# Expert outputs summed onto the tokens by zero-one matmuls in PSUM, in place of a store to DRAM and a gather

## Chip, cores and metric

One core of one Trainium2 chip runs the whole program. The metric is the device time of one execution in microseconds (us); three runs of the kernel before gave a median of 1221.73 us. PE is the matrix engine (TensorE), DVE the vector engine, ACT the scalar engine, POOL is GpSimd, SP only issues DMAs.

## What is computed

Two transformer blocks on 256 tokens of width 1024. The change touches only the last step of the second block, a mixture of experts: of 32 experts, in 4 groups of 8, each token takes the group with the highest logit and in it the two best experts, weighted by a softmax over the two times the group's probability. Everything is fp32.

```python
def hierarchical_moe(h, ...):
    ...
    top_v, top_i = lax.top_k(e_in, TOP_K)                      # TOP_K = 2
    w_top = jax.nn.softmax(top_v, axis=-1) * g_w
    expert_id = g_sel[:, None] * EXPERTS_PER_GROUP + top_i
    combine = jnp.sum(jax.nn.one_hot(expert_id, N_EXPERTS) * w_top[..., None], axis=1)
    hg = jnp.einsum('td,edf->tef', t, w_gate)                  # 1024 -> 256
    hu = jnp.einsum('td,edf->tef', t, w_up)                    # 1024 -> 256
    act = jax.nn.silu(hg) * hu * combine[:, :, None]
    y = jnp.einsum('tef,efd->td', act, w_down)                 # 256 -> 1024

# second_block ends with
h = h + hierarchical_moe(rms_norm_2(h, norm_moe[i]), ...)
return rms_norm_2(h, norm_final)
```

## The kernel before

Up to the experts the program is a sequence of matmul stages whose fp32 weights stream from DRAM in 112 units of 1 MB; each is split into a rounded high part (ACT, L571) and the rest (POOL, L514), and each product is three single-pass fp32r matmuls. The change leaves all that alone.

**Routing.** DVE computes for every token its two experts (`first_of`), and PE counts with 0/1 matrices how many tokens each expert has and which of 512 slots a (token, choice) pair gets, sorted by expert: `posf` holds, per token on its partition, the slots of first and second choice for both token tiles (4 columns). PE then gathers the normalised tokens into slot order by matmuls with a 0/1 matrix (`xg`, L2279 and L2280, eight column blocks), and ACT copies them to `xs` (L885). `tile_rows` gives each expert a window of TS = 64 slots: `start` is the first slot of the window, `dest` the row of a DRAM tensor for every slot and half of the output, far out of range where the slot is not this expert's. `overflow` (DVE, L1676 to L1705) finds up to 7 further windows for experts with more than 64 tokens; PE computes their positions (`od`, L2282 to L2290).

**Tiles.** There are 39 tiles, 32 experts (`e`) and 7 overflow windows (`o`); all 39 are computed, also an empty overflow window, whose weights are not loaded. SP streams three 1 MB units per expert (gate/up in two halves, then down) into a ring of 13 buffers, waiting for the engine that last used a buffer. For tile j:

- POOL `window(j)` copies 64 slots of `xs` to `xw` (L532).
- PE `gate_up(j)`: 16 fp32 matmuls (L2317; the trace has two records for each) in the order part 0, part 1. Gate goes to partitions 0 to 63 of bank j % 2, up to partitions 64 to 127: the two column halves of the array. After half of part 1 come the two transposes of tile j - 1 (`act_transposed`, L2304), into bank 2 + j % 2.
- ACT `silu(j)` (L891), DVE `gate(j)` (L1668) multiplies by up; after the transposes DVE `act_copy(j)` copies them to `aT` (L1674).
- PE `down(j - 1)` follows `gate_up(j)`: 4 fp32 matmuls (L2331) give 64 rows of 1024 columns, as two halves on partitions 0 to 63 and 64 to 127 of bank 4 + j % 2.
- ACT `y_copy` (L897) copies them to `yb`, one of three buffers, and POOL `scatter` (L538) stores them by an indirect DMA to their slots in DRAM.

PE's order is gate_up(0), then for j = 1 to 38 gate_up(j), down(j - 1), and at the end the transposes and down of tile 38. Each engine runs its own list in order and waits on counters.

**End.** When all stores have landed, POOL gathers for each token tile the rows of its first and second choice (L556, four indirect DMAs by `posn`). DVE adds both to x with their weights W1 and W2 (L1715), ACT squares and sums (L909), DVE computes the root by Newton steps (`rstd`, L940 to L951) and scales (L1724), and ACT issues the stores of the output (L914).

## Time and profile before

| | us |
|---|---|
| median of 3 runs | 1221.73 (1219.86 to 1224.12) |
| profiled execution, its own time | 1222.16 |
| its span, first to last instruction | 1220.2 |
| PE, DVE, ACT, POOL busy | 1061.6, 587.7, 428.2, 586.1 |
| mean granted clock of PE | 0.935 of full speed |
| expert tiles, first transposes to last down | 968.7 to 1193.9 |
| rest, to the end of the span | 26.3 |

The busy times are unions over the whole span and mix stages. In a timeline, times count from the span's start; a number after x is how many records of that form are merged; what stands in brackets is the idle time of the engine before and what ended it. The start of a matmul's successor says more than its own length, since matmuls overlap. A window's row gives busy time and count for PE, its weight loads, DVE, ACT and POOL, then the granted clock (1.00 is 2.4 GHz), the busy share of the 16 DMA engines and their rate.

### The profile page before, as it was taken

What the parts mean: (1) busy time and instruction counts of PE and PEld (TensorE: products, weight loads), DVE (VectorE), ACT (ScalarE), POOL (GpSimd) and SP (SyncE); (2) the same over time, 40 slices, a digit from 0 to 9 for tenths busy, and PEclk for the clock granted to TensorE, in tenths of its full rate; (3) what the DMA queues carried; (4) which work ended last, traced back from release to release, by engine and by line L of the source; (5) the groups of instructions that cost most, each with busy time, mean ns of one, the idle gap of its engine ahead of it and who ended that gap; (6) DMA issues with size and microseconds to landing.
All of it is one profiled execution on the core that took longest, in us unless ns stands there. A gap on an engine that the chain in (4) does not pass through costs nothing.

```text
span 1220.2 us, 17979 instructions
## 1 busy us (share of the span) xinstructions
PE 1061.6 (87%) x7022; PEld 866.7 (71%) x7022; DVE 587.7 (48%) x1199; ACT 428.2 (35%) x641; POOL 586.1 (48%) x199
## 2 busy tenths in 40 slices
PE   5997999967876879999998897899985899999991
PEld 4786988967856869999976687788974655544440
DVE  6643256278556665543169986961126511111113
ACT  4543233322225445554434343254432211111111
POOL 4987633425547565564744346677640123222221
PEclk9999798988897889999999898999997899999996
DMA  7554512233334344432442225534443699999983
GB/s 270 177 207 169 173 55 85 86 104 121 114 128 138 112 164 139 138 124 85 165 146 104 70 70 200 180 138 157 154 173 158 237 414 418 417 418 418 418 355 109
DMA packets 35598, 229.05 MB, mean 188 GB/s; under 512 B 6320, under 2 KB 6320, under 8 KB 8768
## 3 DMA queue, kind: packets, MB, share of 16 engines
q1 hardware_dynamic: 30672, 220.07, 48.4%
q0 software_dynamic: 3696, 4.21, 1.1%
q10 hardware_dynamic: 1152, 3.67, 0.8%
q8 instruction: 56, 0.92, 0.3%
q14 instruction: 22, 0.18, 0.0%
HBM read 246.79 MB, written 11.27 MB: 211 GB/s over the span
## 4 chain that ended last, share of the span: by engine, by line
issue 45%; POOL 30%; PE 11%; DMA 11%; DVE 2%; POOLq 1%; ACT 0%; DVEq 0%
POOL wlo L514 30%; DMA ring<-in_experts 10%; PE ps L2317 5%; PE ps L2331 3%; DMA yg<-expert_rows,posn 0%; PE ps L2279 0%; PE ps L2280 0%; PE ps L2304 0%; PE ps L1741 0%; PE ps L1743 0%; PE ps L1742 0%; POOLq L516 0%; DVE x L1715 0%; DVE over L1700 0%; DVE mval L1698 0%
## 5 line engine op out<-in xcount | busy, mean ns | idle before, releaser
L514 POOL TENSOR_TENSOR wlo<-raw,whi 128x2048 fp32r<-128x2048 f32 x112 | 518.0, 4633 | 395.9 <-ACT whi L571 395.6
L1791 PE MATMUL ps<-xhi,whi 128*128 128x256 f32 x960 | 284.6, 296 | 12.2 <-DVE xlo L1197 7.7
L1792 PE MATMUL ps<-xhi,wlo 128*128 128x256 f32 x960 | 278.0, 290 | 0.0
L1793 PE MATMUL ps<-xlo,whi 128*128 128x256 f32 x960 | 277.5, 289 | 0.0
L571 ACT ACTIVATE whi<-raw 128x2048 fp32r<-128x2048 f32 x112 | 213.9, 1914 | 147.9 <-PE ps L1793 78.8
L1791 PEld LDWEIGHTS ps<-xhi,whi 128*128 128x128 f32 x960 | 191.2, 199 | 16.9 <-DVE xlo L1197 7.9
L1792 PEld LDWEIGHTS ps<-xhi,wlo 128*128 128x128 f32 x960 | 191.0, 199 | 1.3 <-issue 0.9
L1793 PEld LDWEIGHTS ps<-xlo,whi 128*128 128x128 f32 x960 | 190.5, 198 | 0.0
L2317 PE MATMUL ps<-ring,xw 128*64 128x256 f32 x1248 | 153.3, 386 | 8.4 <-DMA ring<-in_experts 7.2
L2317 PEld LDWEIGHTS ps<-ring,xw 128*64 128x64 f32 x1248 | 86.9, 138 | 70.0 <-issue 28.2
L1741 PE MATMUL ps<-whi,xhi 128*128 128x512 f32 (+3 forms) x298 | 116.6, 391 | 9.6 <-POOL wlo L514 7.6
L538 POOL DMA_INDIRECT expert_rows<-yb,dest x39 | 38.6, 989 | 169.3 <-ACT yb L897 169.3
L1742 PE MATMUL ps<-wlo,xhi 128*128 128x512 f32 (+3 forms) x298 | 113.7, 381 | 0.0
L1743 PE MATMUL ps<-whi,xlo 128*128 128x512 f32 (+3 forms) x298 | 113.6, 381 | 0.0
L1674 DVE COPY aT<-ps 128x128 f32<-128x128 f32 x39 | 11.4, 292 | 152.4 <-PE ps L2304 152.4
L2331 PE MATMUL ps<-ring,aT 128*64 128x512 f32 x312 | 74.1, 595 | 1.4 <-DMA ring<-in_experts 0.6
L1741 PEld LDWEIGHTS ps<-whi,xhi 128*128 128x128 f32 x298 | 57.0, 191 | 22.6 <-POOL wlo L514 7.2
L1742 PEld LDWEIGHTS ps<-wlo,xhi 128*128 128x128 f32 x298 | 57.0, 191 | 10.5 <-issue 1.0
L891 ACT ACTIVATE sg<-ps 64x256 f32<-64x256 f32 x39 | 14.7, 378 | 141.6 <-PE ps L2317 141.6
L1743 PEld LDWEIGHTS ps<-whi,xlo 128*128 128x128 f32 x298 | 56.8, 191 | 10.2
L948 DVE SCALAR_TENSOR_TENSOR stat<-stat 128x1 f32<-128x1 f32 x78 | 61.8, 815 | 2.0
L1137 DVE TENSOR_REDUCE stat<-ps 128x1 f32<-128x128 f32 (+1 forms) x36 | 11.0, 306 | 92.9 <-PE ps L1852 72.7
(451 smaller groups left out, 1464.9 us busy)
## 6 DMA issues: line engine op xcount, KB each, us to landing
ring<-in_experts SPq DMA_DIRECT2D x117, 1024.0 KB
raw<-in_weights SPq DMA_DIRECT2D x112, 1024.0 KB, 4.9
x<-in_x SPq DMA_DIRECT2D x2, 512.0 KB, 4.7
memt<-in_mem ACTq DMA_DIRECT2D x1, 1024.0 KB, 6.4
out<-xn ACTq DMA_DIRECT2D x4, 256.0 KB, 2.5
expert_rows<-yb,dest POOLq DMA_INDIRECT x39
decay<-in_decay ACTq DMA_DIRECT2D x1, 512.0 KB, 4.0
npost<-in_norm_post ACTq DMA_DIRECT2D x1, 512.0 KB, 5.7
```

The lines of the kernel that those rows point to most:

```text
L514: pool.tensor_tensor(wlo[:, j, :], raw[:, j, :], whi[:, j, :].bitcast(f32), ALU.subtract).then_inc(lo_ready, 1)
L538: pool.indirect_dma_start(ys_d, bass.IndirectOffsetOnAxis(ap=dest[:, k:k + 1], axis=0), yb[:, j % 3, :], None, bounds_check=2 * NSLOT - 1, ...
L571: act.activation(whi[:, n % NSPL, :], raw[:, n % NRAW, :], ACT.Copy).then_inc(hi_ready, 1)
L948: do(v.scalar_tensor_tensor(t[i], dst, m[i], dst, ALU.mult, ALU.mult))
L1741: mm(out, lh, rh, start=first, stop=False, skip_group_check=skip)
L1742: mm(out, lh, rl, start=False, stop=False, skip_group_check=skip)
L1743: return mm(out, ll, rh, start=False, stop=last, skip_group_check=skip)
L1791: mm(o_, wh[:, k, cc], hi[:, k0 + r0 + k, :], start=first, stop=False, skip_group_check=True)
L1792: mm(o_, wl[:, k, cc], hi[:, k0 + r0 + k, :], start=False, stop=False, skip_group_check=True)
L1793: ins = mm(o_, wh[:, k, cc], lo[:, k0 + r0 + k, :], start=False, stop=last, skip_group_check=True)
L2317: ins = mm(ps[j % 2][h * TS:h * TS + TS, 0:256], rows, wt[:, k, 256 * h:256 * h + 256], start=first, stop=last)
L2331: ins = mm(ps[4 + j % 2][h * TS:h * TS + TS, :], aT[:, j % 2, k * TS:k * TS + TS], wt[:, k, 512 * h:512 * h + 512], start=k == 0, stop=k == 1)
```

## The change

No expert row is stored to DRAM. The router's weight multiplies the activations ahead of the down matmul, and the rows of every tile are added to the tokens in four PSUM banks (4 to 7: two token tiles by two column halves) that accumulate over all 39 tiles.

- Before the loop, DVE makes `wpick` (for each token its weight at its two slots, 512 wide) and `diag` (a slot number on the diagonal); PE multiplies both with a matrix of ones, which gives on every partition the weight of each slot (`wrow`) and the slot numbers of all tokens (`posT`); ACT copies both out. `mine` is the slot number per partition and tile, far away where the slot is not the tile's.
- POOL `weights(j)` copies 64 weights of the window to `wx`, and `act_copy` becomes a multiply by them.
- DVE `owners(j)` builds the 0/1 matrix `sT`: 128 partitions (64 slots, twice) by 256 tokens.
- y comes into one bank (3) instead of two, the transposes into one (2) instead of two. ACT `y_hi` copies each half of y, rounded to fp32r, and DVE `y_lo` subtracts it to get the rest, on the other 64 partitions, so that 128 partitions hold 64 high and 64 low rows.
- PE `combine(j)`: four fp32r matmuls of 128x512 with `sT` as the stationary operand. combine(j - 2) stands in gate_up(j), between its two parts; the last two stand at the end.
- At the end DVE adds the four banks to x.

The core of the diff:

```diff
     W += [("mem", j) for j in range(4)]
     W += [("xS", 0), ("xT", 0), ("xS", 1), ("xT", 1), ("xS", 2), ("xS", 3), ("xT", 2), ("xT", 3)]
     O += [("xO", h) for h in range(4)]
-    W += [("rtt", 0), ("cn", 0), ("ds", 0), ("od", 0)]
+    W += [("rtt", 0), ("cn", 0), ("ds", 0), ("wr", 0), ("pT", 0), ("od", 0)]
...
-        yb = at("yb", A + 8 * KB, [P, 3, 512])
-        ac = at("ac", A + 14 * KB, [TS, 2, 256])
+        yhl = at("yhl", A + 8 * KB, [P, 2, 2, 512], f32r)
+        ac = at("ac", A + 28 * KB, [TS, 2, 256])
         match = at("match", A + 16 * KB, [P, NOVER, 32 * NSTEP])
         mval = at("mval", A + 19 * KB, [P, NOVER, 32 * NSTEP])
         aT = at("aT", A + 22 * KB, [P, 2, 2 * TS])
         nfin = at("nfin", A + 24 * KB, [P, DM])
         xs = at("xs", base + 9 * UW * 4, [P, 8, NSLOT])
-        yg = at("yg", base + 9 * UW * 4 + 16 * KB, [P, 2, TT, DM])
+        a = base + 9 * UW * 4 + 16 * KB
+        posT = at("posT", a, [P, 2 * S])
+        sT = at("sT", a + 2 * KB, [P, 2, S], f32r)
+        wrow = at("wrow", a + 4 * KB, [P, NSLOT])
+        wx = at("wx", a + 6 * KB, [P, 2, TS])
+        wpick = at("wpick", a + 8 * KB, [P, TT, NSLOT])
+        diag = at("diag", a + 12 * KB, [P, 4, P])
+        wtmp = at("wtmp", a + 14 * KB, [P, NSLOT])
...
+            starts = {}
+
             def window(j):
                 kind, k = TILES[j]
                 if kind == "o":
                     pool.wait_ge(sem("over_ready"), 1)
                 first = pool.value_load(start[0:1, k + NEXP * (kind == "o"):k + NEXP * (kind == "o") + 1], min_val=0, max_val=NSLOT - TS)
+                starts[j] = first
                 if j >= 2:
                     pool.wait_ge(sem("gu_full"), j - 1)
                 pool.tensor_copy(xw[:, j % 2, :, :], xs[:, :, bass.ds(first, TS)]).then_inc(sem("rows_ready"), 1)
 
-            def scatter(j):
-                kind, k = TILES[j]
-                k += NEXP * (kind == "o")
-                pool.wait_ge(sem("y_copied"), j + 1)
-                pool.indirect_dma_start(ys_d, bass.IndirectOffsetOnAxis(ap=dest[:, k:k + 1], axis=0), yb[:, j % 3, :], None,
-                                        bounds_check=2 * NSLOT - 1, oob_is_err=False).then_inc(stored[j % 3], 16)
+            def weights(j):
+                first = starts.pop(j)
+                if j >= 2:
+                    pool.wait_ge(sem("aT_ready"), j - 1)
+                pool.tensor_copy(wx[:, j % 2, :], wrow[:, bass.ds(first, TS)]).then_inc(sem("wx_ready"), 1)
 
             pool.wait_ge(sem("start_ready"), 1)
             for k in range(4, 8):
                 wait_done(pool, ("xg", k))
             window(0)
             window(1)
-            pool.wait_ge(sem("dest_ready"), 1)
+            wait_done(pool, ("wr", 0))
             for j in range(NT):
+                weights(j)
                 if j + 2 < NT:
                     window(j + 2)
-                scatter(j)
-            for b in range(3):
-                pool.wait_ge(stored[b], 16 * ((NT - 1 - b) // 3 + 1))
-            rows = ys_d.rearrange("(s h) d -> s (h d)", h=2)
-            for t in range(TT):
-                for c in range(2):
-                    pool.indirect_dma_start(yg[:, c, t, :], None, rows, bass.IndirectOffsetOnAxis(ap=posn[:, 2 * c + t:2 * c + t + 1], axis=0),
-                                            bounds_check=NSLOT - 1, oob_is_err=False).then_inc(sem(f"back{t}"), 16)
...
+            copy(("wr", 0), wrow[:, :])
+            copy(("pT", 0), posT[:, :])
+
             def silu(j):
                 act.wait_ge(sem("gu_full"), j + 1)
                 if j >= 2:
                     act.wait_ge(sem("gated"), j - 1)
                 act.activation(sg[:, j % 2, :], ps[j % 2][0:TS, 0:256], ACT.Silu).then_inc(sem("silu_ready"), 1)
 
-            def y_copy(j):
+            def y_hi(j):
                 act.wait_ge(sem("y_full"), j + 1)
-                if j >= 3:
-                    act.wait_ge(stored[j % 3], 16 * (j // 3))
-                act.activation(yb[:, j % 3, :], ps[4 + j % 2][:, :], ACT.Copy).then_inc(sem("y_copied"), 1)
+                if j >= 2:
+                    act.wait_ge(sem("combined"), j - 1)
+                act.activation(yhl[0:TS, j % 2, 0, :], ps[3][0:TS, :], ACT.Copy)
+                act.activation(yhl[TS:P, j % 2, 1, :], ps[3][TS:P, :], ACT.Copy).then_inc(sem("y_hi_ready"), 1)
 
             for j in range(NT):
                 silu(j)
                 if j:
-                    y_copy(j - 1)
+                    y_hi(j - 1)
                 if j == 4:
                     act.dma_start(nfin[:, :], nfin_d).then_inc(sem("nfin_loaded"), 16)
-            y_copy(NT - 1)
+            y_hi(NT - 1)
...
-            def tile_rows(first, last, w, ws, start_, dest_, ready):
+            def tile_rows(first, last, w, ws, start_, mine_, ready):
...
-                do(v.tensor_scalar(r[:, 3, :], r[:, 0, :], 2.0, C("half"), ALU.mult, ALU.add))
                 sync()
                 do(v.tensor_tensor(r[:, 4, :], r[:, 1, :], r[:, 2, :], ALU.mult))
                 sync()
                 do(v.tensor_scalar(r[:, 5, :], r[:, 4, :], -FAR, FAR, ALU.mult, ALU.add))
                 sync()
-                v.tensor_tensor(dest_, r[:, 5, :], r[:, 3, :], ALU.add).then_inc(sem(ready[1]), 1)
+                v.tensor_tensor(mine_, r[:, 5, :], r[:, 0, :], ALU.add).then_inc(sem(ready[1]), 1)
...
-            tile_rows(off, row[:, 6, :], NEXP, row[:, 7, :], start[:, 0:NEXP], dest[:, 0:NEXP], ("start_ready", "dest_ready"))
-            v.tensor_copy(posn[:, :], posf[:, :]).then_inc(sem("posn_ready"), 1)
+            tile_rows(off, row[:, 6, :], NEXP, row[:, 7, :], start[:, 0:NEXP], mine[:, 0:NEXP], ("start_ready", "mine_ready"))
+            for i in range(4):
+                ins = v.tensor_scalar(diag[:, i, :], ident, posf[:, i:i + 1], None, ALU.mult)
+            ins.then_inc(sem("diag_ready"), 1)
...
+            for t in range(TT):
+                do(v.tensor_scalar(wpick[:, t, :], ramp[:, :], posf[:, t:t + 1], col(W1 + t), ALU.is_equal, ALU.mult))
+                do(v.tensor_scalar(wtmp[:, :], ramp[:, :], posf[:, 2 + t:3 + t], col(W2 + t), ALU.is_equal, ALU.mult))
+                sync()
+                v.tensor_tensor(wpick[:, t, :], wpick[:, t, :], wtmp[:, :], ALU.add).then_inc(sem("wpick_ready"), 1)
+                dve.wait_ge(sem("wpick_ready"), t + 1)
...
-                v.tensor_copy(aT[:, j % 2, :], ps[2 + j % 2][:, 0:2 * TS]).then_inc(sem("aT_ready"), 1)
+                dve.wait_ge(sem("wx_ready"), j + 1)
+                v.tensor_tensor(aT[:, j % 2, :].rearrange("p (f s) -> p f s", f=2), ps[2][:, 0:2 * TS].rearrange("p (f s) -> p f s", f=2),
+                                wx[:, j % 2, :].unsqueeze(1).to_broadcast([P, 2, TS]), ALU.mult).then_inc(sem("aT_ready"), 1)
+
+            def owners(j):
+                kind, k = TILES[j]
+                k += NEXP * (kind == "o")
+                if j >= 2:
+                    dve.wait_ge(sem("combined"), j - 1)
+                do(v.tensor_scalar(sT[:, j % 2, :], posT[:, 0:S], mine[:, k:k + 1], None, ALU.is_equal))
+                sync()
+                v.scalar_tensor_tensor(sT[:, j % 2, :], posT[:, S:2 * S], mine[:, k:k + 1], sT[:, j % 2, :].bitcast(f32), ALU.is_equal, ALU.add).then_inc(sem("owners_ready"), 1)
+
+            def y_lo(j):
+                dve.wait_ge(sem("y_hi_ready"), j + 1)
+                v.tensor_tensor(yhl[TS:P, j % 2, 0, :], ps[3][0:TS, :], yhl[0:TS, j % 2, 0, :].bitcast(f32), ALU.subtract)
+                v.tensor_tensor(yhl[0:TS, j % 2, 1, :], ps[3][TS:P, :], yhl[TS:P, j % 2, 1, :].bitcast(f32), ALU.subtract).then_inc(sem("y_lo_ready"), 1)
...
+            wait_done(dve, ("pT", 0))
             for j in range(NT):
                 gate(j)
+                if j:
+                    y_lo(j - 1)
+                owners(j)
                 act_copy(j)
-
-            for t in range(TT):
-                dve.wait_ge(sem(f"back{t}"), 32)
-                for c, w in ((0, W1), (1, W2)):
-                    do(v.scalar_tensor_tensor(x[:, t, :], yg[:, c, t, :], col(w + t), x[:, t, :], ALU.mult, ALU.add))
-                    sync()
-                v.tensor_copy(stat[:, MISC + 4 + t:MISC + 5 + t], x[:, t, 0:1]).then_inc(sem("h3_ready"), 1)
+            y_lo(NT - 1)
+
+            dve.wait_ge(sem("combined"), NT)
+            for t in range(TT):
+                for h in range(2):
+                    d = slice(512 * h, 512 * h + 512)
+                    ins = v.tensor_tensor(x[:, t, d], ps[4 + 2 * t + h][:, :], x[:, t, d], ALU.add)
+                ins.then_inc(sem("h3_ready"), 1)
...
+            pe.wait_ge(sem("diag_ready"), 1)
+            pe.wait_ge(sem("wpick_ready"), TT)
+            begin(("wr", 0))
+            for t in range(TT):
+                ins = mm(pj(("wr", 0))[:, :], ones, wpick[:, t, :], start=t == 0, stop=t == 1)
+            end(ins, ("wr", 0))
+            begin(("pT", 0))
+            for i in range(4):
+                ins = mm(pj(("pT", 0))[:, i * P:i * P + P], ones, diag[:, i, :], start=i == 0, stop=i == 3, skip_group_check=True)
+            end(ins, ("pT", 0))
...
             def act_transposed(j):
                 pe.wait_ge(sem("gated"), j + 1)
-                if j >= 2:
-                    pe.wait_ge(sem("aT_ready"), j - 1)
+                if j:
+                    pe.wait_ge(sem("aT_ready"), j)
                 for f in range(2):
-                    ins = nc.tensor.transpose(ps[2 + j % 2][:, f * TS:f * TS + TS], ac[:, j % 2, f * P:f * P + P], ident[0:TS, 0:TS])
+                    ins = nc.tensor.transpose(ps[2][:, f * TS:f * TS + TS], ac[:, j % 2, f * P:f * P + P], ident[0:TS, 0:TS])
                 ins.then_inc(sem("aT_full"), 1)
 
             def gate_up(j):
@@ -2315,6 +2358,8 @@
                         rows = xw[:, j % 2, 4 * part + k, :]
                         for h in range(2):
                             ins = mm(ps[j % 2][h * TS:h * TS + TS, 0:256], rows, wt[:, k, 256 * h:256 * h + 256], start=first, stop=last)
+                        if (part, k) == (0, 3) and j >= 2:
+                            combine(j - 2)
                         if (part, k) == (1, 1) and j:
                             act_transposed(j - 1)
                     if part == 0:
@@ -2324,19 +2369,29 @@
             def down(j):
                 wt = unit(j, 2).rearrange("p (k c) -> p k c", k=2)
                 pe.wait_ge(sem("aT_ready"), j + 1)
-                if j >= 2:
-                    pe.wait_ge(sem("y_copied"), j - 1)
+                if j:
+                    pe.wait_ge(sem("y_lo_ready"), j)
                 for k in range(2):
                     for h in range(2):
-                        ins = mm(ps[4 + j % 2][h * TS:h * TS + TS, :], aT[:, j % 2, k * TS:k * TS + TS], wt[:, k, 512 * h:512 * h + 512], start=k == 0, stop=k == 1)
+                        ins = mm(ps[3][h * TS:h * TS + TS, :], aT[:, j % 2, k * TS:k * TS + TS], wt[:, k, 512 * h:512 * h + 512], start=k == 0, stop=k == 1)
                 ins.then_inc(sem("y_full"), 1)
+
+            def combine(j):
+                pe.wait_ge(sem("owners_ready"), j + 1)
+                pe.wait_ge(sem("y_lo_ready"), j + 1)
+                for t in range(TT):
+                    for h in range(2):
+                        ins = mm(ps[4 + 2 * t + h][:, :], sT[:, j % 2, t * P:t * P + P], yhl[:, j % 2, h, :], start=j == 0, stop=j == NT - 1)
+                ins.then_inc(sem("combined"), 1)
 
             gate_up(0)
             for j in range(1, NT):
                 gate_up(j)
                 down(j - 1)
             act_transposed(NT - 1)
+            combine(NT - 2)
             down(NT - 1)
+            combine(NT - 1)
```

## Rows read from the trace of the kernel before

**Rows 1.** Windows: busy us (count) per engine, granted clock, DMA share, GB/s.

```profile
1000.00:1050.00 50.00, 50.00 (x378) 26.65 (x376) 6.43 (x18) 8.52 (x18) 14.45 (x18) 1.00 1.02 417
...
1180.00:1190.00 10.00, 8.82 (x64) 4.19 (x62) 1.32 (x4) 1.35 (x3) 2.20 (x3) 1.00 0.54 220
```

**Rows 2.** Chain that ended last, expert tiles and tail: start us, us, what.

```profile
1048.30 22.55 DMA ring<-in_experts
...
1191.96 1.95 PE ps L2331 x8
...
1202.58 5.69 DMA yg<-expert_rows,posn
```

**Rows 3.** DMA queues of the page: packets, MB, share of 16 engines.

```profile
q1 hardware_dynamic: 30672, 220.07, 48.4%
```

**Rows 4.** Timeline of PE, one whole tile: start us, us, line, operation, tiles.

```profile
974.29 0.33 PE L2304 MATMUL ps<-cst,ac 64*128 64x64 f32 x2
974.56 1.08 PE L2317 MATMUL ps<-ring,xw 128*64 128x256 f32 x8
975.47 1.89 PE L2331 MATMUL ps<-ring,aT 128*64 128x512 f32 x8
977.19 2.76 PE L2317 MATMUL ps<-ring,xw 128*64 128x256 f32 x24
979.88 0.34 PE L2304 MATMUL ps<-cst,ac 64*128 64x64 f32 x2
```

**Rows 5.** Timeline of PE: single-pass fp32r 128x512 matmuls after a wait.

```profile
909.37 0.47 PE L1741 MATMUL ps<-whi,xhi 128*128 128x512 f32 x1 [1.75 <-POOL wlo L514]
...
910.36 0.39 PE L1742 MATMUL ps<-wlo,xhi 128*128 128x512 f32 x1
```

**Rows 6.** Timeline of PE: from fp32r matmuls to fp32 ones.

```profile
956.84 0.39 PE L2280 MATMUL ps<-pick,xnl 128*128 128x512 f32 x1
957.16 0.63 PE L2287 MATMUL ps<-cst,flt 32*128 32x32 f32 x4
```

**Rows 7.** Timeline of PE: first transposes; the instruction behind the first down matmuls.

```profile
968.71 0.34 PE L2304 MATMUL ps<-cst,ac 64*128 64x64 f32 x2 [0.94 <-DVE ac L1668]
...
971.60 2.76 PE L2317 MATMUL ps<-ring,xw 128*64 128x256 f32 x24
```

**Rows 8.** Timeline of ACT: silu, copy of y, and a pair of PSUM copies.

```profile
970.10 0.38 ACT L891 ACTIVATE sg<-ps 64x256 f32<-64x256 f32 x1 [4.51 <-PE ps L2317]
971.82 0.60 ACT L897 ACTIVATE yb<-ps 128x512 f32<-128x512 f32 x1 [1.34 <-PE ps L2331]
...
154.37 1.08 ACT L593 ACTIVATE zrT<-ps 128x512 f32<-128x512 f32 x2
```

**Rows 9.** Timeline of DVE: gate of two tiles, pairs of PSUM reads.

```profile
968.23 0.42 DVE L1668 TENSOR_TENSOR ac<-sg,ps 64x256 f32<-64x256 f32 x1
...
970.51 0.42 DVE L1668 TENSOR_TENSOR ac<-sg,ps 64x256 f32<-64x256 f32 x1 [1.14 <-ACT sg L891]
...
627.33 1.28 DVE L1434 SCALAR_TENSOR_TENSOR zt<-zt,ps 128x512 f32<-128x512 f32 x2
...
355.26 1.41 DVE L1257 SCALAR_TENSOR_TENSOR tmp<-ps,stat,npost 128x512 f32<-128x512 f32 x2
```

**Rows 10.** Timeline of DVE before the loop; idle time in brackets.

```profile
944.37 0.88 DVE L1622 TENSOR_SCALAR pick<-ramp,posf 128x512 fp32r<-128x512 f32 x2
...
951.09 0.21 DVE L1687 TENSOR_SCALAR key<-key 128x96 f32<-128x96 f32 x1
958.78 0.26 DVE L1690 TENSOR_TENSOR key<-ps,key 128x96 f32<-128x96 f32 x1 [7.48 <-PE ps L2289]
```

**Rows 11.** Timeline of DVE: first instruction after both tokens' sums.

```profile
1211.02 0.15 DVE L940 TENSOR_SCALAR stat<-stat 128x1 f32<-128x1 f32 x1
```

**Rows 12.** Windows: earlier stretches with a partly idle PE.

```profile
100.00:120.00 20.00, 15.87 (x120) 13.41 (x119) 2.23 (x6) 9.68 (x6) 15.95 (x4) 0.91 0.36 117
340.00:360.00 20.00, 16.45 (x70) 12.73 (x68) 6.31 (x17) 6.78 (x11) 9.50 (x2) 1.00 0.44 154
```

More of the change, by code:

```diff
@@ L467, in program @@
         ring_loaded = [sem(f"ring_loaded{i}") for i in range(NRING)]
-        stored = [sem(f"stored{i}") for i in range(3)]
         @block.sync
@@ L2369, in constants @@
     put("slot", p % TS)
-    put("half", p // TS)
     diff = np.arange(S)[None, :] - p[:, None]
@@ L2436 @@
     out = nc.dram_tensor("out", (P, TT, DM), mybir.dt.float32, kind="ExternalOutput").ap()
-    rows = nc.dram_tensor("expert_rows", (2 * NSLOT, 512), mybir.dt.float32, kind="Internal").ap()
-    program(nc, *args, out, rows)
+    program(nc, *args, out)
     r = run_bass_kernel_spmd(nc, [arrays], core_ids=[0])
```

9 lines of the change are left out of this document (4 added, 5 removed).

## Prediction

> **What bounds the kernel now.** I read the windows first, then the chain of waits, then the timelines of each engine over one tile, since the change touches only the expert tiles and what follows them. In the windows the weight stream runs at 417 GB/s from 980 us until it ends near 1185 us, and PE is busy as well: all of 50 us in one stretch, 8.82 of 10 in the last with a granted clock of 1.00 [rows 1]. So the stage has two limits close together. The stream: queue q1 moved 220.07 MB [rows 3]; 112 units of 1.0486 MB for the earlier stages and 1.97 MB of other inputs leave 100.7 MB, which is 96 units, so none of the seven overflow tiles loads a weight. At 417 GB/s a unit takes 2.51 us and an expert 7.54 us. PE: in the saturated part one tile goes from transposes to transposes in 979.88 - 974.29 = 5.59 us (0.27 transposes, 0.91 last quarter of gate/up, 1.72 down, 2.69 first three quarters) [rows 4], and it does so for all 39 tiles, empty or not: 218 us. The chain says the same: PE alone at first, and from 1048.30 us on waits for the ring [rows 2]. From the instruction behind the first down (971.60) to the start of the last down (1191.96) it is 220.4 us [rows 2, 7], 5.96 per tile over 37 tiles: **PE has 0.37 us of slack per tile**, no more. After the last down the chain runs through the copy, the store and the gather to the sums; from that down to the end of the span it is 1220.2 - 1191.96 = 28.2 us.
>
> The profiled run took 1222.16 us, 1.96 above its span, and lies 0.43 above the median of 1221.73. I add to its own time.
>
> **Part 1, PE work that is new.** Each tile gets four single-pass fp32r matmuls of 128x512. Such a run after a wait takes 910.36 - 909.37 = 0.99 us for four [rows 5], and going back to fp32 matmuls took 0.32 instead of the usual quarter of that row, 0.25: I add 0.09 to be near it [rows 6]. So 1.08 us per tile. Bounds: 0.91 (no switch, four at the later spacing of about 0.23) to 1.6 (0.3 for entering and for leaving the column-split form, which no row shows). Nothing is taken off PE in the loop. Where it lies: on the path, since the slack is 0.37.
>
> **Part 2, the new wait.** combine(j-1) stands in PE's queue behind the first half of gate_up(j+1), that is behind half of gate/up after down(j-1). It needs y_lo(j-1). From the first matmul after down to that point I count: y_full reaches ACT 971.82 - 971.60 = 0.22 [rows 7, 8]; two ACT copies of 512 columns 1.08 [rows 8] (64 partitions each instead of 128, taken at the same price; the upper bound is 2 x 0.60); ACT to DVE 970.51 - 970.48 = 0.03 [rows 8, 9]; two DVE reads of PSUM of 512 columns 1.30, between the pairs at 1.28 and 1.41 [rows 9]; DVE to PE 968.71 - 968.65 = 0.06 [rows 7, 9]. Sum L = 2.69. In that time PE has only the first half of gate/up, 2.69 - 0.91 = 1.78 us [rows 4]. So PE stalls 0.91 us in every tile, and queued behind the stall are the second half of gate/up, the transposes and the next down, and through them silu, gate and the next y. Bounds for L: 2.66 to 2.92, and to none of it seen (the rival below).
>
> A tile then takes L 2.69 + combine 1.08 + 0.91 + 0.27 + 0.91 + 1.72 = **7.58 us**. That is just over the 7.54 us in which the stream brings an expert, and seven tiles bring nothing, so the stream no longer ends last; the ring of 13 units stays ahead.
>
> A rule of the Trainium skill speaks against another piece of this edit: Perfetto Trace Analysis, section Optimizing Tensor Performance, says that independent matmul groups should rotate through PSUM banks so that evacuating one overlaps the next, and the change puts y and the transposes on one bank each where they had two. By that rule alone a tile could not be shorter than L plus a down, 2.69 + 1.72 = 4.41 us. By the rows this lies under 7.58, and under 5.59 too: down(j) comes after combine(j-1), which has waited for the same y_lo. I price the single banks at nothing; no row of before shows a single bank.
>
> **Part 3, what hides.** owners(j) and act_copy(j) stand behind y_lo(j-1) on DVE: two operations on 256 columns, some 0.9 us at the prices of a 512-column compare (0.44) and of the gate (0.42) [rows 9, 10], then 0.3 for the copy, now a multiply. They end about 3.9 us into the tile, down wants them at 2.69 + 1.08 + 2.09 = 5.86. Without that cover it would be 1.2 per tile. POOL loses 39 indirect stores from its queue, so window(j+2) no longer waits for the copy of y, and gains a 64-column copy; both run a tile ahead of their use. The stores' own traffic overlapped the stream, and only the last one and the gather were on the chain.
>
> **Part 4, before the loop.** PE gets six fp32 matmuls: two of 512 columns and four of 128 ahead of the overflow positions. Four down matmuls of 512 columns that share the array in pairs take 1.72 [rows 4], so 512 full-width columns cost 0.86, and the sum is 3 x 0.86 = 2.58 us (bounds 1.3, if they pair, to 5.2). DVE waits for PE there (7.48 us idle until 958.78), so its new work, four scalings and six operations of 512 columns at 0.44 to 0.70, at most 5 us [rows 9, 10], lies beside the gathers on PE. The key, the overflow search and the first gate all move by +2.58.
>
> **Part 5, the tail.** From the start of the last down: 1.98 to ACT (its 1.95 and 0.03) [rows 2], 1.08 + 0.03 + 1.30 + 0.06 for the split, 0.99 + 0.16 for four matmuls and the last one's end, 0.05, four adds out of PSUM 2.60, and from the first rstd after both sums to the end of the span 1220.2 - 1211.02 = 9.18 [rows 11]. Sum 17.4 against 28.2 now: **-10.8 us**. The store and the gather, whose last transfer alone held the chain 5.69 us [rows 2], are gone.
>
> **The sum.** First instruction behind down(0): 971.60 + 2.58 = 974.18. 37 tiles of 7.58: 280.5, so 1254.7. The last tile has no gate/up after it: L + combine, 3.77, then the last down at 1258.4. Tail 17.4: span 1275.9. Plus 1.96: **1278 us**, +56 (loop +66.5 with the start, tail -10.8).
>
> **The rivals.** (a) *No stall.* If the split of y is done by the time PE is through half of gate/up, a tile costs 1.78 + 1.08 + 3.81 = 6.67 and the time is 1278 - 37 x 0.91 = 1244. For it: 64 partitions instead of 128 in each step. Against: each step is priced by columns in the rows, and it would have to be a third shorter. (b) *The clock falls.* With 0.91 of 7.58 us idle PE is busy 88%. A stretch with 15.87 of 20 us busy had 0.91 of full clock, one with 16.45 had 1.00 [rows 12]. At 0.91, part of the time at 1.2 GHz instead of 2.4, the 4.89 us of PE work behind the stall grow by 0.48 per tile: 1278 + 18 = 1296. Against: the stalls are short and regular, and the present loop kept 1.00 with a tenth idle [rows 1]. (c) *The other side: the stream still hides it.* If the stall vanishes and combine costs at most the 0.37 us of slack per tile, the loads stay last, and only start and tail change: 1222.16 + 2.58 - 10.8 = 1214, faster. It decides at 0.37 us of PE time per tile; four fp32r matmuls at 0.23 are already 0.91. (d) Between: combine on PE at half its price without a stall, 37 x (6.13 - 5.96) = +6, less 8: about 1220, no change.
>
> **How the numbers follow.** Stall and combine both on the path (1278): 0.76. (a) 0.09, (b) 0.10, (c) 0.03, (d) 0.02. The likeliest case alone spans 1270 (7.38 per tile) to 1305 (8.30 per tile, L 2.92 and combine 1.6). The range of eight in ten goes from 1260, since L may be shorter by half the stall, to 1302, which takes in (b). About 0.3% (4 us) is what can be told from no change here. Faster is (c), 0.03; same is (d), 0.02; slower 0.95.
>
> **What would show it.** Right: waits of PE for DVE's y_lo line at combine, about 0.9 us in 37 tiles; a tile period near 7.6 us on PE; no wait for the ring after the first tiles and a lower mean rate of the stream, 83 units in some 286 us or near 300 GB/s; loop start 2.6 us later; from the last down to the end 17 us. Wrong: a period of 6.7 with no such wait (a), a period over 8 with a granted clock under 0.95 (b), or ring waits as now (c). The prediction fails most easily in L, which enters 37 times: 0.1 us there is 3.7 us.

## The result, and the profile after

The changed kernel takes 1293.94 us (median of four executions, 1290.27 to 1299.21), the kernel before 1221.77 beside it: a ratio of 1.059 (95% interval 1.054 to 1.064), 72 us slower. The prediction was 1278, in a range of 1260 to 1302. The profiled execution of the changed kernel is the slowest of the four, 1299.21 us with a span of 1297.4, so the steps below are compared with that one: 21.3 us above the prediction.

In the changed kernel gate/up is L2360, transposes L2347, down L2376, combine L2384; `y_hi` is L900 and L901, `y_lo` L1701 and L1702, `owners` L1695 and L1697, `act_copy` L1687. First PE over one whole tile, to be held against [rows 4] (start us, us, line, operation, tiles; idle time before and what ended it in brackets):

```profile
1000.49 1.89 PE L2376 MATMUL ps<-ring,aT 128*64 128x512 f32 x8
1002.21 1.90 PE L2360 MATMUL ps<-ring,xw 128*64 128x256 f32 x16
1005.19 1.18 PE L2384 MATMUL ps<-yhl,sT 128*128 128x512 f32 x4 [1.08 <-DVE yhl L1702]
1006.29 1.08 PE L2360 MATMUL ps<-ring,xw 128*64 128x256 f32 x8
1007.31 0.34 PE L2347 MATMUL ps<-cst,ac 64*128 64x64 f32 x2
1007.58 1.08 PE L2360 MATMUL ps<-ring,xw 128*64 128x256 f32 x8
1008.49 1.89 PE L2376 MATMUL ps<-ring,aT 128*64 128x512 f32 x8
```

From down to down it is 1008.49 - 1000.49 = 8.00 us where the kernel before needs 5.59 of PE time. The second half of gate/up, which followed the first directly, now starts 2.18 us later: 1.08 of waiting and 1.10 of combine. The chain of waits through the same tile says what PE waited for (start, us, what):

```profile
1002.43 0.36 ACT yhl L900
...
1003.03 0.60 ACT yhl L901
...
1003.65 0.68 DVE yhl L1701
...
1004.35 0.70 DVE yhl L1702
...
1005.19 1.18 PE ps L2384 x4
```

(The first copy lasts 0.60 us as well; the chain gives its end to a piece of another queue.) Here the chain leaves PE for ACT and DVE and comes back in every tile; before it stayed on PE or went to the ring [rows 2]. The list of waits of PE over the whole span (us in total, times, longest) has this line at its head, and no line for the ring:

```profile
PE ps L2384 <- DVE yhl L1702: 45.5, 39, 2.8
```

The windows (columns as in [rows 1]) show the other side of it, and that the clock held while the loop ran:

```profile
1000.00:1250.00 250.00, 216.38 (x1444) 111.49 (x1440) 91.28 (x187) 48.72 (x94) 25.38 (x64) 1.00 0.86 318
1250.00:1270.00 20.00, 16.75 (x116) 8.75 (x112) 8.07 (x16) 4.30 (x8) 1.03 (x3) 1.00 0.00 1
```

PE is busy 216.38 of 250 us, 87%, at a granted clock of 1.00. The stream runs at 318 GB/s in place of 417 and has nothing left to bring (1 GB/s) while PE still works: the loads no longer end last.

Last the tail, PE and then DVE:

```profile
1276.87 1.17 PE L2384 MATMUL ps<-yhl,sT 128*128 128x512 f32 x4 [2.55 <-DVE yhl L1702]
1278.05 3.42 PE L2376 MATMUL ps<-ring,aT 128*64 128x512 f32 x8
```

```profile
1285.59 2.48 DVE L1749 TENSOR_TENSOR x<-ps,x 128x512 f32<-128x512 f32 x4 [1.46 <-PE ps L2384]
```

From the start of the last down to the end of the span it is 1297.4 - 1278.05 = 19.35 us; the kernel before needs 28.2. So the store and the gather are really gone from the end, and what they gave back is 9 us against some 80 lost in the loop.

### The profile page after: what moved, and what is told of

Same layout as the page of the kernel before. It is cut to its first block, busy times and chain, and to the rows that moved or that the text cites. A ratio compares the mean times of both kernels' runs of the same rounds, so it can differ in the third digit from the quotient of the medians.

```text
span 1297.4 us, 18553 instructions
## 1 busy us (share of the span) xinstructions
PE 1110.0 (86%) x7190; PEld 892.0 (69%) x7190; DVE 674.7 (52%) x1360; ACT 452.2 (35%) x682; POOL 549.1 (42%) x195
## 4 chain that ended last, share of the span: by engine, by line
issue 45%; POOL 28%; PE 18%; DVE 6%; ACT 2%; POOLq 0%; DVEq 0%; ACTq 0%
POOL wlo L519 28%; PE ps L2360 6%; PE ps L2376 5%; PE ps L2384 4%; DVE yhl L1702 2%; DVE yhl L1701 2%; ACT yhl L901 2%; PE ps L2347 1%; PE ps L2312 0%; PE ps L2313 0%; PE ps L1774 0%; PE ps L1776 0%; PE ps L1775 0%; POOLq L521 0%; DVE over L1728 0%
## 5 line engine op out<-in xcount | busy, mean ns | idle before, releaser
L2360 PE MATMUL ps<-ring,xw 128*64 128x256 f32 x1248 | 158.0, 386 | 0.8 <-DVE key L1718 0.8
L540 POOL COPY xw<-xs 128x512 f32 x39 | 23.9, 614 | 296.4 <-PE ps L2360 264.6
L2360 PEld LDWEIGHTS ps<-ring,xw 128*64 128x64 f32 x1248 | 83.8, 137 | 66.5 <-issue 26.0
L2384 PE MATMUL ps<-yhl,sT 128*128 128x512 f32 x156 | 45.7, 414 | 45.5 <-DVE yhl L1702 45.5
L2376 PE MATMUL ps<-ring,aT 128*64 128x512 f32 x312 | 76.5, 613 | 0.0
L2384 PEld LDWEIGHTS ps<-yhl,sT 128*128 128x128 f32 x156 | 26.3, 188 | 66.4 <-issue 63.0
L1701 DVE TENSOR_TENSOR yhl<-ps,yhl 64x512 fp32r<-64x512 f32 x39 | 26.7, 684 | 86.4 <-ACT yhl L901 86.4
```

Of the source, the lines that this page charges most:

```text
L1701: v.tensor_tensor(yhl[TS:P, j % 2, 0, :], ps[3][0:TS, :], yhl[0:TS, j % 2, 0, :].bitcast(f32), ALU.subtract)
L2360: ins = mm(ps[j % 2][h * TS:h * TS + TS, 0:256], rows, wt[:, k, 256 * h:256 * h + 256], start=first, stop=last)
L2376: ins = mm(ps[3][h * TS:h * TS + TS, :], aT[:, j % 2, k * TS:k * TS + TS], wt[:, k, 512 * h:512 * h + 512], start=k == 0, stop=k == 1)
L2384: ins = mm(ps[4 + 2 * t + h][:, :], sT[:, j % 2, t * P:t * P + P], yhl[:, j % 2, h, :], start=j == 0, stop=j == NT - 1)
```

## The experiments

The theory is the one of the prediction: a tile is longer by the wait for the split of y and by the four matmuls on PE, each in full. The experiments take one of the two away at a time, then half of one, and at last put the sum by matmuls where the theory says that it costs nothing. Each is given with its ratio to the kernel before, run beside it.

**The combine later, nothing else changed.** combine(j - 2) moves from the middle of gate_up(j) to just before down(j - 1):

```diff
                             ins = mm(ps[j % 2][h * TS:h * TS + TS, 0:256], rows, wt[:, k, 256 * h:256 * h + 256], start=first, stop=last)
-                        if (part, k) == (0, 3) and j >= 2:
-                            combine(j - 2)
...
             for j in range(1, NT):
                 gate_up(j)
+                if j >= 2:
+                    combine(j - 2)
                 down(j - 1)
```

Here combine(j) stands before the down of tile j + 1, behind the whole of gate/up of tile j + 2.

> The changed kernel with one edit: combine(j - 2) stands behind gate_up(j) as a whole instead of between its two parts. Theory A (the wait for y_lo at combine is paid in full because only half of gate/up lies in front of it): with all of gate/up in front, 3.9 us, the wait of 2.98 us is covered; a tile takes 1.78 + 1.02 + 0.27 + 0.91 + 1.10 + 1.72 = 6.8 us instead of 8.0, 37 x 1.2 = 44 us less: 1246 to 1254 us. Theory B (y in one bank is what costs: the next down waits for both copies of the last y wherever combine stands): the period stays near 8.0 and the time near 1294 us.

Measured: 1250.52 us, ratio 1.024 (1.021 to 1.027). PE over one tile:

```profile
1045.31 2.76 PE L2360 MATMUL ps<-ring,xw 128*64 128x256 f32 x24
...
1048.26 1.08 PE L2360 MATMUL ps<-ring,xw 128*64 128x256 f32 x8
1049.28 1.20 PE L2382 MATMUL ps<-yhl,sT 128*128 128x512 f32 x4
1050.40 1.94 PE L2374 MATMUL ps<-ring,aT 128*64 128x512 f32 x8
1052.17 1.03 PE L2360 MATMUL ps<-ring,xw 128*64 128x256 f32 x8
```

No idle time stands in a bracket any more, and of the 39 waits two are left, both at the end:

```profile
PE ps L2382 <- DVE yhl L1702: 5.3, 2, 2.8
```

The tile is 1052.17 - 1045.31 = 6.86 us, and 43 of the 72 us are back. Two things follow. The wait was worth all of its length, although ACT and DVE do exactly the same work as before. And y still sits in one bank and the transposes in one: with the wait gone, the single banks hold up nothing in a tile of this length. What is left, 6.86 - 5.59 = 1.27 us per tile, is PE work: the combine at 1.12, and some 0.15 where gate/up and down stand beside it (1.02 for the last quarter, which took 0.91, and 1.77 for down, which took 1.72).

**Nothing summed.** The combines of the first 38 tiles are left out; the last one runs at the end, so the output holds the last tile's rows alone. Split, owners and all waits of ACT and DVE but those for combine stay.

```diff
-                        if (part, k) == (0, 3) and j >= 2:
-                            combine(j - 2)
...
-            combine(NT - 2)
             down(NT - 1)
             combine(NT - 1)
```

> The changed kernel without the combine matmuls of the first 38 tiles; the split of y, the 0/1 matrices and the single banks stay, and combine of the last tile too. It leaves out the sum over those 38 tiles. Theory A (PE work plus the wait at combine are the whole loss of the loop): the weight stream ends last again, the loop falls back to 220 us, and what is left is the start (+3 us, and the first down at a lower clock) and the tail (about -9): 1214 to 1220 us. Theory B (single bank): a period that is still longer than 6 us by the wait for y_lo ahead of down, 1230 us or more.

Measured: 1219.24 us, ratio 0.998 (0.996 to 1.000). PE:

```profile
1041.24 2.79 PE L2356 MATMUL ps<-ring,xw 128*64 128x256 f32 x24
...
1044.23 1.08 PE L2356 MATMUL ps<-ring,xw 128*64 128x256 f32 x8
1045.43 1.94 PE L2370 MATMUL ps<-ring,aT 128*64 128x512 f32 x8
1047.17 1.06 PE L2356 MATMUL ps<-ring,xw 128*64 128x256 f32 x8
```

The tile is 1047.17 - 1041.24 = 5.93 us. So the combines with their wait carry 1293.94 - 1219.24 = 75 us, and everything else that the change adds is paid by what it removes. The time lies in the range expected, but not for the whole reason that was expected. 5.93 is close to the 5.96 of the kernel before, where the ring set it; here no wait of PE for the ring is left, so the stream does not end last. What lengthens the tile is a piece of the "hidden" work: the last quarter before down takes 1045.43 - 1044.23 = 1.20 in place of 0.91. down waits for `aT`, since on DVE `act_copy` stands behind `y_lo` and `owners` and ends at 1045.32, where the quarter would be over at 1045.14:

```profile
1045.03 0.29 DVE L1685 TENSOR_TENSOR aT<-ps,wx 128x128 f32<-128x128 f32 x1
```

So the single bank of theory B does not show, but its `y_lo` holds down up by another way. In the changed kernel PE comes to down later in the tile, which covers this; when the loop gets shorter, that goes.

**Half of the wait.** `y_hi` signals after each half, so that DVE starts on the first while ACT copies the second:

```diff
-                act.activation(yhl[0:TS, j % 2, 0, :], ps[3][0:TS, :], ACT.Copy)
+                act.activation(yhl[0:TS, j % 2, 0, :], ps[3][0:TS, :], ACT.Copy).then_inc(sem("y_hi_ready"), 1)
...
-                dve.wait_ge(sem("y_hi_ready"), j + 1)
+                dve.wait_ge(sem("y_hi_ready"), 2 * j + 1)
                 v.tensor_tensor(yhl[TS:P, j % 2, 0, :], ps[3][0:TS, :], yhl[0:TS, j % 2, 0, :].bitcast(f32), ALU.subtract)
+                dve.wait_ge(sem("y_hi_ready"), 2 * j + 2)
```

> The changed kernel with one edit: each of the two copies of y by ACT signals by itself, so that DVE takes the first rest while ACT copies the second half (other partitions of the same bank). Combine stays where it is. Theory A (the latency from the end of down to y_lo enters the period one to one): it falls by one copy, 0.6 us, from 2.98 to about 2.4; period 7.4, 37 x 0.6 = 22 us less, 1268 to 1276 us. Theory C (PE work and clock set the period, the latency doesn't): no change, near 1294 us.

Measured: 1272.37 us, ratio 1.041 (1.039 to 1.043), and in the list of PE's waits

```profile
PE ps L2385 <- DVE yhl L1703: 21.9, 39, 2.2
```

In one tile:

```profile
1047.28 1.17 PE L2385 MATMUL ps<-yhl,sT 128*128 128x512 f32 x4 [0.48 <-DVE yhl L1703]
```

The wait at combine fell from 1.08 to 0.48 us, 0.60 per tile, which is one of ACT's two copies; 37 x 0.60 = 22, and the time fell by 21.6. So each 0.1 us of this wait is 3.7 us, as the prediction had it.

**Another form of the split and of the matmuls.** One ACT copy and one DVE subtraction over all 128 partitions, in place of two each over 64. High and low rows then lie side by side on the same partitions, and the sum takes eight matmuls over 64 partitions, alternating between the two halves of the array's rows:

```diff
-                act.activation(yhl[0:TS, j % 2, 0, :], ps[3][0:TS, :], ACT.Copy)
-                act.activation(yhl[TS:P, j % 2, 1, :], ps[3][TS:P, :], ACT.Copy).then_inc(sem("y_hi_ready"), 1)
+                act.activation(yhl[:, j % 2, 0, :], ps[3][:, :], ACT.Copy).then_inc(sem("y_hi_ready"), 1)
...
-                    for h in range(2):
-                        ins = mm(ps[4 + 2 * t + h][:, :], sT[:, j % 2, t * P:t * P + P], yhl[:, j % 2, h, :], start=j == 0, stop=j == NT - 1)
+                    for i in range(2):
+                        for h in range(2):
+                            r = slice(h * TS, h * TS + TS)
+                            ins = mm(ps[4 + 2 * t + h][:, :], sT[r, j % 2, t * P:t * P + P], yhl[r, j % 2, i, :], start=j == i == 0, stop=j == NT - 1 and i == 1)
```

> The changed kernel with y split by one copy of 128 partitions and one subtraction, no change of partitions; combine becomes eight matmuls over 64 partitions each (upper and lower half of the array, two banks) instead of four over 128. Combine stays where it is. Theory A: latency 0.22 + 0.60 + 0.03 + 0.69 + 0.15 = 1.69 us, under the 1.78 of half gate/up, so no stall. If the two halves of the array run side by side, combine costs 4 x 0.22 as before and a tile takes 6.8 us: 1246 to 1254 us, the same as with combine moved. If they run one after the other, combine costs 8 x 0.22 and a tile 7.6 us: 1276 to 1284 us.

Measured: 1249.10 us, ratio 1.022 (1.020 to 1.023). PE and DVE:

```profile
1042.49 1.90 PE L2358 MATMUL ps<-ring,xw 128*64 128x256 f32 x16
1044.32 1.20 PE L2384 MATMUL ps<-yhl,sT 64*128 64x512 f32 x8
1045.44 1.08 PE L2358 MATMUL ps<-ring,xw 128*64 128x256 f32 x8
...
1049.35 1.90 PE L2358 MATMUL ps<-ring,xw 128*64 128x256 f32 x16
```

```profile
1043.34 0.69 DVE L1700 TENSOR_TENSOR yhl<-ps,yhl 128x512 fp32r<-128x512 f32 x1 [1.51 <-ACT yhl L900]
```

The split is done at 1044.0, before PE asks for it at 1044.32: no wait, and the combine stands where the change put it. The tile is 6.86 us again, to the hundredth that of the late combine. This is rival (a) of the prediction, reached by halving the two steps, not because 64 partitions are quicker than 128: they are not, 0.59 against 0.60 on ACT, 0.68 against 0.69 on DVE.

**Half of the matmuls.** The same, with only the rounded part of y summed; `y_lo` and four of the eight matmuls are left out, and the sum lacks the low part.

```diff
-                if j:
-                    y_lo(j - 1)
...
-            y_lo(NT - 1)
...
-                    for i in range(2):
+                    for i in range(1):
```

> As e4_rowtile, but combine adds only the rounded part of y: four matmuls over 64 partitions in two pairs instead of eight in four. It leaves out the rest that DVE subtracts, and that subtraction. Theory A (without a stall each microsecond of PE work is a microsecond of the tile): combine falls from 1.12 to about 0.67 (four spacings of 0.23 become two), a tile from 6.86 to 6.4, 37 x 0.45 = 17 us less than e4: 1230 to 1235 us; still more than before, since PE is over its 0.37 us of slack. Theory C (switching the array between forms is what costs, not the columns): combine stays near 1.1 and the time near 1249 us.

Measured: 1230.45 us, ratio 1.008 (1.005 to 1.011). The tile is 6.40 us (1052.87 - 1046.47):

```profile
1046.47 1.90 PE L2355 MATMUL ps<-ring,xw 128*64 128x256 f32 x16
1048.30 0.73 PE L2381 MATMUL ps<-yhl,sT 64*128 64x512 f32 x4
1048.96 1.08 PE L2355 MATMUL ps<-ring,xw 128*64 128x256 f32 x8
...
1052.87 1.90 PE L2355 MATMUL ps<-ring,xw 128*64 128x256 f32 x16
```

Here 0.66 us per tile still cost more than the tail gives back. Eight matmuls or four: 0.46 us less of combine and 0.46 less of tile, neither with a wait. With the run without combines, whose tile holds 0.29 us of waiting for `aT`, there are three points: 5.93, 6.40 and 6.86 us per tile, and 1219.2, 1230.5 and 1249.1 us. In the loop alone (from the instruction behind the first down to the last transposes) the profiles give 219.3, 236.9 and 254.2 us, so both steps, 17.7 and 17.3, are 37 tiles of 0.47 or 0.46. The whole times step by 11.2 and 18.7, since the ends differ too: from the last transposes to the end of the span it is 23.5, 16.8 and 19.3 us. Without combines the last down waits 3.72 us for `aT`.

**The sum by matmuls for the last experts alone.** If the gain sits in the tail and the loss in every tile, the store and the gather should stay for all tiles but the last. The kernel before, with the rows of the last two experts kept out of the store: their rows in DRAM are set to zero early, the gather goes out after the store of tile 36, and eight fp32 matmuls with a weighted 0/1 matrix add the two tiles in PSUM while the gather flies. The matrix is made before the loop.

```diff
                 if j + 2 < NT:
                     window(j + 2)
-                scatter(j)
+                if j < NT - LATE:
+                    scatter(j)
...
             down(NT - 1)
+            for i in range(LATE):
+                j = NT - LATE + i
+                pe.wait_ge(sem("y_copied"), j + 1)
+                for t in range(TT):
+                    for h in range(2):
+                        r = slice(h * TS, h * TS + TS)
+                        ins = mm(ps[ACC[2 * t + h]][:, :], lateS[r, i, t, :], yb[r, j % 3, :], start=i == 0, stop=i == LATE - 1)
+            ins.then_inc(sem("combined"), 1)
```

> The kernel before, with the matmul summation for the last two experts alone: tiles 0 to 36 are stored and gathered as before (the two last experts' rows are stored as zeros ahead of the loop), the gather starts after tile 36, and the rows of the last two tiles are added by fp32 matmuls over 64 partitions with weighted 0/1 matrices behind the last down. Theory A (in the loop the sum costs PE time that isn't there, in the tail it removes a store and a gather that are on the chain): the loop stays at 220 us, the gather lands about 1198 us, the sums end near 1203 instead of 1211 us: 6 to 9 us faster, 1213 to 1216 us. Theory D (the store and gather beside the weight stream become slower by as much): within 3 us of before.

Measured: 1215.81 us, ratio 0.997 (0.995 to 0.999), 4 us faster than the 1220.09 beside it, where 6 to 9 were expected. PE's last down, and DVE's first addition of gathered rows:

```profile
1188.68 1.94 PE L2385 MATMUL ps<-ring,aT 128*64 128x512 f32 x8 [0.43 <-DMA ring<-in_experts]
```

```profile
1195.31 2.61 DVE L1757 SCALAR_TENSOR_TENSOR x<-yg,stat,x 128x1024 f32<-128x1024 f32 x2 [6.72 <-DMA yg<-expert_rows,posn]
```

The same addition in the kernel before, whose last down started at 1191.96 [rows 2]:

```profile
1205.34 2.60 DVE L1715 SCALAR_TENSOR_TENSOR x<-yg,stat,x 128x1024 f32<-128x1024 f32 x2 [13.48 <-DMA yg<-expert_rows,posn]
```

The gather lands 1195.31 - 1188.68 = 6.6 us after the start of the last down, where the first addition of gathered rows came 13.4 us after it before; the adds out of PSUM take 2.6 of that back, and the tail is 23.5 us in place of 28.2. Theory D is there in part: the last store, issued at 1181.98 while the stream still ran, let the gather go 6.7 us later, at 1188.69; before, with the stream over, the last store took 3.3 us for that (1195.31 to 1198.61). Of the expected gain 1.8 us are lost at the start, and not to the preparation: the first transposes come 11.96 us (965.10 - 953.14) after the last gather matmul, as they did before (968.71 - 956.84 = 11.87) [rows 6, 7]. But then a quarter of gate/up and the first down take 1.5 and 2.8 us (up to 969.69) in place of 0.9 and 1.7, in a window with a granted clock of 0.63:

```profile
965.37 1.76 PE L2371 MATMUL ps<-ring,xw 128*64 128x256 f32 x8
966.90 2.96 PE L2385 MATMUL ps<-ring,aT 128*64 128x512 f32 x8
```

**Three experts, and the preparation inside the loop.** The same for the last three experts. Their matrix is made in tiles 2 to 7, where DVE, ACT and PE have room; the product of tile 36 stands between the halves of the last gate/up, and DVE adds the gathered rows first and the banks last.

```diff
+                        if (part, k) == (0, 3) and j == NT - 1:
+                            late(0)
...
             act_transposed(NT - 1)
             down(NT - 1)
+            late(1)
+            late(2)
```

> The kernel before, with the matmul summation for the last three experts only, its preparation moved into tiles 2 to 7 and the gathered rows added ahead of the PSUM banks. Theory (the wait and the 1.08 us sit in every tile only because every tile is summed; the gain sits in the tail alone): the run with two late experts had its gather landed 6.6 us after the start of the last down and a first gate some 1.8 us late from 4.6 us of preparation on DVE. With a third late expert the last store is one tile earlier, so the gathered rows are added by some 5 us after the start of the last down, the banks are complete at about 6.5 (three products of 1.85 us, one of them ahead of the last down, where it takes under 1 us), two pairs of adds 2.6, then 9.2 to the end: 18.3 us from the last down to the end in place of 23.5, plus the 1.8 at the start: 1215.8 - 5 - 2 = 1209 us (1206 to 1213), about 11 us or 0.9% faster than before. Rival: the stores and the gather collide with the last loads of the stream, so that the gather lands no earlier, or the early products delay the last down by what they save: 1214 to 1218, no better than two late experts.

Measured: 1213.00 us, ratio 0.994 (0.992 to 0.996) to 1220.92 beside it. This version beats both kernels, by 8 us and by 81. Its end, PE and DVE:

```profile
1188.80 1.99 PE L2402 MATMUL ps<-yb,lateS 64*128 64x512 f32 x8
...
1195.49 1.94 PE L2390 MATMUL ps<-ring,aT 128*64 128x512 f32 x8 [0.43 <-issue]
```

```profile
1196.74 5.25 DVE L1767 SCALAR_TENSOR_TENSOR x<-yg,stat,x 128x1024 f32<-128x1024 f32 x4 [1.35 <-DMA yg<-expert_rows,posn]
```

The gathered rows are there 1.25 us after the start of the last down, and from that start to the end of the span it is 1213.8 - 1195.49 = 18.3 us, as expected. The 4 us by which the time missed the expectation lie ahead of that. From the instruction behind the first down (974.13) to the last down it is 221.4 us, 2.4 more than with two experts: the product of tile 36 takes 1.92 of it on PE, where under 1 was expected, and the short waits for the ring around it did not swallow it, as had been hoped. And moving the preparation gave back 0.4 us at the start, not the 1.8 expected, since it had not been the cause: the clock falls at the first down here too (0.65).

## Why the prediction was right, and by how much its steps missed

The likeliest case came out: the wait and the combine both on the path, no wait for the ring, PE at 87% and full clock. The steps, against the profiled run (1299.21 us, 21.3 above 1278):

**The instruction behind down(0)**, predicted at 974.18, came at 978.25, 4.1 later. Of these 2.9 are not the change: the last gather matmul, ahead of everything that it touches, started at 959.72 where it was 956.84 [rows 6]; in the runs of the experiments it lay between 952.9 and 959.2. The six new matmuls took 962.65 - 959.95 = 2.70 us, where 2.58 was predicted. The other 1.1 us are a step that the sum did not have. PE from there on:

```profile
959.95 1.88 PE L2319 MATMUL ps<-wpick,cst 128*128 128x512 f32 x4
...
962.65 0.63 PE L2330 MATMUL ps<-cst,flt 32*128 32x32 f32 x4
...
965.00 6.26 PE L2360 MATMUL ps<-ring,xw 128*64 128x256 f32 x56 [0.83 <-DVE key L1718]
973.66 0.34 PE L2347 MATMUL ps<-cst,ac 64*128 64x64 f32 x2 [2.40 <-DVE ac L1680]
...
975.09 3.33 PE L2376 MATMUL ps<-ring,aT 128*64 128x512 f32 x8
```

The same stretch in the kernel with the late combine, where it is the same work:

```profile
958.22 7.95 PE L2360 MATMUL ps<-ring,xw 128*64 128x256 f32 x56 [0.83 <-DVE key L1718]
966.88 0.33 PE L2347 MATMUL ps<-cst,ac 64*128 64x64 f32 x2 [0.71 <-DVE ac L1680]
...
968.08 1.94 PE L2374 MATMUL ps<-ring,aT 128*64 128x512 f32 x8
```

The first seven eighths of the two gate/ups take either 6.26 us or 7.95. Where they took 7.95 (five experiments; 7.89 before), PE then waits 0.7 to 0.9 us for the first gate, whose time the overflow search on DVE sets, and the first down takes 1.9. Where they took 6.26 (the changed kernel and both versions with the late experts), PE waits 2.1 to 2.6 us and the down runs slow. So PE runs slow once in this stretch: early, where the wait for DVE takes it up, or late, where it is on the path. The granted clock shows it: with the late combine it is 0.65 from 958.20 to 962.00 and 1.00 at the first down, in the changed kernel 1.00 over all of the 6.26 us and 0.54 from 975.09 to 978.25, the first down. From the last gather matmul to the instruction behind the first down it is 16.9 us in all five experiments with the six matmuls and 18.53 in the changed kernel. The windows of the slow downs, first and last, have granted clocks of 0.63 and 0.72, that is, part of the time at 1.2 GHz:

```profile
975.00:979.00 4.00, 4.00 (x18) 1.56 (x18) 0.42 (x1) 0.91 (x2) 0.79 (x2) 0.63 0.62 197
1276.00:1282.00 6.00, 4.59 (x12) 1.50 (x12) 1.84 (x5) 0.49 (x1) 0.00 (x0) 0.72 0.00 0
```

What decides between early and late is open; no run here was made for it.

**The tile** is the term that was mis-sized: 7.99 us (295.7 us from 978.25 over 37 tiles) where 7.58 was predicted, so 15.3 of the 21.3 us. In the rows of one tile:

| step | predicted | measured |
|---|---|---|
| down's successor to ACT | 0.22 | 1002.43 - 1002.21 = 0.22 |
| two ACT copies, and on to DVE | 1.08 + 0.03 | 1003.65 - 1002.43 = 1.22 |
| two DVE subtractions | 1.30 | 1004.35 + 0.69 - 1003.65 = 1.39 |
| DVE to PE | 0.06 | 1005.19 - 1005.04 = 0.15 |
| L, all of these | 2.69 | 2.98 |
| combine | 1.08 | 1.10 |
| quarter of gate/up behind it | 0.91 | 1.02 |
| transposes, quarter, down | 0.27 + 0.91 + 1.72 | 0.27 + 0.91 + 1.72 |

L was to lie between 2.66 and 2.92 and lies above both. The ACT pair was taken from a pair of 128-partition copies that starts its second copy before the first has ended, 1.08 for two [rows 8]; the two copies here stand 0.60 apart, one behind the other. The upper bound of 2 x 0.60 was written down and was the right price. For DVE the dearer of the two pairs, 1.41, would have been. The bound of 1.6 for the combine held 0.3 us each for entering and for leaving the column-split form, which no run shows: what is seen is 1.10, and 0.11 more on the quarter behind it. The last term of L, DVE to PE, was taken from the transposes' wait [rows 7, 9]; here it is 0.09 longer; why, no run shows. That the wait was in full on the path is shown by the late combine and by the half wait; that the combine was, by the step from eight matmuls to four.

**What hides** did, but with less room than was predicted. `owners` ends at 1005.95, 2.5 us before down starts at 1008.49. `act_copy` was to end with it, 3.9 us into the tile; that left out that it needs the transposes, which come at 1007.31, and it ends at 1007.97, 0.5 us before down. In the run without combines, where down could start 3.9 us into the tile in place of 6.3, 0.29 us per tile stick out; what they would cost with no cover at all, 1.2 by the prediction, no run shows. POOL stayed off the path: its two copies for a tile take some 0.8 us in 8. The rule of the Trainium skill that matmul groups should rotate through PSUM banks (Perfetto Trace Analysis, Optimizing Tensor Performance) was priced at nothing. The late combine bears that price out: one bank each for y and for the transposes, a tile of 6.86 us, and no wait but the two at the end.

**The tail** was predicted at 17.4 us and is 19.35. From the start of the last down to the adds it is 1285.59 - 1278.05 = 7.54 in place of 5.65, and from the adds on as predicted, 11.8. Most of the 1.9 us is the last down: 3.42 us behind 2.55 us of waiting, in the second window above; the rest is L again. In the run with one copy and one subtraction, where that wait is 1.25 us, the last down takes 1.94. The length of the wait does not settle it, though: with the late combine it is 2.54 us and the last down takes 1.94 too, and the combine after it is the slow one (2.04 us, granted clock 0.50).

**The rivals.** (a), no stall, is not this kernel but the late combine and the run with one copy: 1250.5 and 1249.1 us, 5 to 6 above the 1244 that (a) was given, since the tile is 6.86 and not 6.67. (b), the clock, did not decide in the loop (1.00 at 87%) and did at the first and the last down, some 3 us in sum. It was given 1296, near the time measured, by a mechanism that did not act: a time that fits is no proof of its cause. (c) and (d) fell with 1.12 us of PE work per tile against 0.37 of slack; the run with half of the matmuls shows that even 0.66 is too much.

Of the 72 us, then, the forecast missed 16, most of it in the tile, and there in L. Start, tile and tail all came out longer than predicted, so no two errors cancelled.

## What to carry to other kernels

Before work is moved onto an engine that has no slack in a loop, multiply it by the number of turns and set it against what it saves once: here 0.37 us of slack, 1.27 us of new PE work and 39 turns against 9 to 11 us at the end. If the saving is at the end only, do it for the last few turns alone, with their preparation in the loop's spare time: three experts of 32 gave most of the tail and kept the stream's pace. And where an engine waits for a chain through two others, move its place in the queue first; that cost nothing here and gave back 43 of 72 us.

## What the hardware showed beyond what was expected

Two copies of 64 partitions out of one bank, one for each half of the partitions, did not overlap on ACT (0.60 us apart), and cost as much each as one copy of 128 partitions (0.60). Two subtractions on DVE, each with its result on the other half, stood 0.70 apart, against 0.69 for one of 128. That one even let DVE's next instruction start 0.60 us after it (1043.34 to 1043.94), before its own end; behind the second of the two it was 0.73 (1004.35 to 1005.08). Splitting by partitions halved nothing here.

Eight fp32r matmuls over 64 rows, alternating between the halves of the array, took 1.12 us, as long as four over 128 rows (1.10), where one after the other they would need some 1.8 (an estimate: eight times the 0.23 between single fp32r matmuls of 512 columns, 959.50 to 959.72): both halves worked at once, and the split into high and low rows cost PE nothing either way.

The granted clock fell at single matmul groups behind waits of 2.4 and 2.55 us (0.63 and 0.72 in their windows, 3.33 and 3.42 us for a down), and stayed at 1.00 through 270 us of loop in which PE waited 1.08 us in every tile. Such a slow stretch cost time only where PE waited for no other engine behind it: the same loss in the first gate/ups (7.95 us in place of 6.26) was free, as PE's wait for DVE behind it was shorter by as much (0.71 in place of 2.40).

An indirect store took 6.7 us from its issue to the gather that waited for it while the last loads of the stream were still running, and 3.3 us after them. These are single stores, and no run separates the cause.
